# Forget gates worked out as rows, and the delta rule's last sum as two products of high and low parts

## The chip, the cores and the metric

The kernel runs on one core of a Trainium2 chip. The metric is device time in microseconds (us) of one execution, the median of several. PE is TensorE (matrix products), DVE VectorE, ACT ScalarE, POOL GpSimd, SP the engine that issues most transfers.

## The reference, cut to what matters

Two blocks stand one behind the other; 512 positions, 1024 channels. In the first block a projection feeds a stick-breaking attention (8 heads) and a gated delta rule (4 heads of 128), and the delta rule takes its decay and its weight per position from eight narrow columns of the projection:

```python
g = (-jnp.exp(a_log) * jax.nn.softplus(gdn_a + dt_bias)).transpose(0, 2, 1)
beta = jax.nn.sigmoid(gdn_b).transpose(0, 2, 1)
o_g = gated_delta_rule_chunked(q_g, k_g, v_g, g, beta)   # cumulative sums of g inside a chunk
o_g = merge_heads(rms_norm(o_g, gdn_norm_w)) * jax.nn.silu(gdn_gate)
```

The "last sum" is the one in that `rms_norm`: the squares of a head's 128 outputs, added over the head dimension. The second block has an attention whose forget gate is also made of eight narrow columns: the log of a sigmoid of column plus bias, and its running sum along the 512 positions.

## The kernel before, in words

Most of the work is dense products of 128 x 512. A float32 operand is kept as a high and a low part in a fast form (f32r), and a product is three f32r products (high x high, high x low, low x high). A slab of weights of 128 x 1024 is loaded by SP, cast to its high part by ACT (`split`, L1286), and its low part is taken by POOL (L2538, raw minus high). A tile of 24 products follows (`Tall`, L497). Everything smaller is put between those products by hand: `tiles.to(n)` runs the big products up to number n, then the small PE instructions of the next line come. So the order on PE is fixed by these numbers, and each engine runs its own list in order, held by semaphores.

**Opening.** The eight narrow columns of the first block are one narrow product over hT (its result is 64 rows x 512 in bank 5, high part's rows 0 to 7 and low part's rows 32 to 39 of the weights). Before the change DVE copies that (L1976), PE turns it into columns (`narrow_rows`, L562, at place 112), and the gates are worked out on tiles of 128 positions x 16 (sp_z, gates). Three fp32 products (L598, at place 142) with the matrices `upper`, `after` and `ones` make the running sums, and L610 and L614 the same sums along a row for the first head group; the sums for the others go through memory (`g_sums`, `g_all`). `least` (L1950) and `times` (L1954) are steps of the convolution's SiLU on q, k and v of the delta rule (tiles g, shown also as X, XT, PP, tmp).

**Delta rule.** Four head groups i = 0 to 3, the first three each beside eight tiles of the projection (192 products, places 0 to 192), the last beside the merge tiles. In group i the order at the end is: `delta_from_state` (L689, L691) and `delta_chunk` (L696, L698) for chunks 1 to 3, then `delta_o_sum` (L704): ACT squares the outputs (L1457), DVE adds a term (L2109, into tmp), PE multiplies by a matrix of ones, ACT takes logarithm and exponential (L1461, L1463), DVE scales (L2111, L2113), and only then a convolution step (L1954) can finish kT of the next group, which PE transposes (`delta_k_rows`, L623, at place 4 of the next group). The stick-breaking attention runs between (stick_weights copies L1498, products L753).

**Second block.** The narrow product's result is turned into columns (L562 again, f_sums), a running sum is made by products with `upper` and `ones` (L976, L978), turned back (L982), written to memory in four transfers (`cums`) and read back into rows.

Of the kernel before, what the change touches and what calls it, by code (L numbers as in the profile page):

```python
# [12 lines left out]
P = 128  # L13
# [79 lines left out]
class Memory:  # L93


    def __init__(self, nc):
# [76 lines left out]
        self.g_rows = at("g_rows", r4 + 30 * KB, [16, P])  # L173
# [18 lines left out]
        self.gbuf = [take(f"g{n}", [P, T]) for n in range(16)]  # L192
        self.diag, self.diag_inv = (take(name, [P, P]) for name in ("diag", "diag_inv"))
# [23 lines left out]
        self.f_sums = at("f_sums", once, [64, T])  # L217
        self.cumT = self.f_sums[0:32, 0:P]
# [27 lines left out]
def delta_done(i):  # L246
    return 5 + 4 * (i - 1) if i else 0
# [108 lines left out]
def sync_program(nc, t, out, m, s):  # L356
# [28 lines left out]
    for n in range(32):  # L385
# [12 lines left out]
        if n == 15:  # L398
            sp.wait_ge(s.cols, 3)
            sp.dma_start(m.g_sums.rearrange("h (c p) -> (h c) p", p=P), m.g_rows).then_inc(s.g_out, 16)  # L400
        if n == 16:
            sp.wait_ge(s.g_out, 16)
            for h in range(1, 4):
                sp.dma_start(m.g_all[:, h, :], m.g_sums[h].partition_broadcast(P)).then_inc(s.g_out, 16)
        if n == 3:
# [32 lines left out]
    def sums_for(i):  # L438
        if i == 0:
            sp.wait_ge(s.cum_out, 16 * NT)  # L440
        if i > 1:
            sp.wait_ge(s.f_dve[0], 16 * (i - 2) + 13)
            sp.wait_ge(s.f_dve[1], 16 * (i - 2) + 13)
        sp.dma_start(m.cum[:, 2 * (i % 2):2 * (i % 2) + 2, :], m.cums[2 * i:2 * i + 2, :].partition_broadcast(P)).then_inc(s.f_c[i % 2], 16)

    for n in range(24):
        i, c = divmod(n, 6)
        tall(SLABS_B + n, w2, w2, B_COLS[c] + i * P, 4)
        if n == 10:
            sp.wait_ge(s.small_dve, 30)  # L450
            for j in range(NT):
                sp.dma_start(chunk(m.cums, j), m.cumT[8 * j:8 * j + 8, :]).then_inc(s.cum_out, 16)
        if n == 11:
            sums_for(0)
            sums_for(1)
        if n == 20:
            sums_for(2)
# [19 lines left out]
def tensor_program(nc, m, s):  # L477
# [82 lines left out]
    def narrow_rows(sums, acc):  # L560
        for j in range(NT):
            p = pe.matmul(acc[:, j * 8:(j + 1) * 8], sums[:, j * P:(j + 1) * P], mat["eye32"][0:64, 0:8], start=True, stop=True)  # L562
        return p


# [192 lines left out]
    for i in range(3):  # L758
# [5 lines left out]
        if i == 0:  # L764
            tiles.to(20)
            delta_decay_first()
            delta_gate_rows()
# [39 lines left out]
        tiles.to(153)  # L807
        delta_from_state(i, 1)
        tiles.to(155)
        delta_chunk(i, 1)  # L810
        tiles.to(158)
        delta_from_state(i, 2)
        tiles.to(160)
# [3 lines left out]
        tiles.to(162)  # L817
        delta_chunk(i, 3)
        tiles.to(172)
# [62 lines left out]
    tiles.to(227)  # L882
# [85 lines left out]
    pe.wait_ge(s.small_dve, 24)  # L968
    narrow(m.wf_s, banks[2]).then_inc(s.small_pe, 1)
    tiles.to(109)  # L970
    pe.wait_ge(s.small_dve, 26)
    narrow_rows(m.f_sums, banks[6]).then_inc(s.small_pe, 1)
    tiles.to(124)
    pe.wait_ge(s.small_dve, 28)
    cum = banks[7][:, 0:32].rearrange("p (t h) -> p t h", t=4)
    pe.matmul(cum, mat["upper"], m.fl, start=True, stop=True)  # L976
    for j in range(1, NT):
        p = pe.matmul(cum[:, j:NT, :], mat["ones"], m.fl[:, 0:NT - j, :], start=False, stop=True, skip_group_check=True)  # L978
    p.then_inc(s.small_pe, 1)
    tiles.to(129)  # L980
    pe.wait_ge(s.small_dve, 29)
    pe.transpose(banks[7][0:32, P:2 * P], m.stat[:, 0:32], ident).then_inc(s.small_pe, 1)  # L982
# [9 lines left out]
    def diff_v_rows(i, pair):  # L992
        if i:
            pe.wait_ge(s.d_mix, i)
        else:
            pe.wait_ge(s.small_dve, 30)
# [280 lines left out]
def scalar_program(nc, t, m, s):  # L1277
# [112 lines left out]
    def delta_q_square(i):  # L1390
        if i:
            act.wait_ge(s.o_dve, 4 * (i - 1) + 2)
# [27 lines left out]
    act.wait_ge(s.small_dve, 13)  # L1420
    act.activation(m.sp_e, m.sp_z, ACT.Abs).then_inc(s.small_act, 1)
    exponential(tmp, s.q_dve, 1, s.q_sig)
    act.wait_ge(s.small_act, 3)
    act.activation(m.sp_e, m.sp_e, ACT.Exp, scale=-1.0).then_inc(s.small_act, 1)
    act.wait_ge(s.small_act, 4)
    act.activation(m.sp_e, m.sp_e, ACT.Ln, bias=m.one_c).then_inc(s.small_act, 1)
    act.activation(m.ea, m.alog, ACT.Exp).then_inc(s.small_act, 1)
    exponential(XT, s.k_dve, 1, s.k_sig)
    act.activation(m.be, m.ab[:, :, 4:8], ACT.Exp, scale=-1.0).then_inc(s.small_act, 1)
# [4 lines left out]
    act.wait_ge(s.small_pe, 3)  # L1434
    gb = banks[7].rearrange("p (a n) -> p a n", a=8)
    act.copy(m.gcum, gb[:, 0, 0:16].rearrange("p (h c) -> p h c", h=4))
    for n in range(3):
        act.activation(m.gates[:, :, 2 + n, :], gb[:, n, 0:16].rearrange("p (h c) -> p h c", h=4), ACT.Exp).then_inc(s.small_act, 1)

    def delta_decay(i):  # L1440
        act.wait_ge(s.decay_diff, 2 * i + 2)
        act.activation(misc, m.g_all[:, i, :] if i else banks[7], ACT.Exp).then_inc(s.decay_exp, 1)
# [11 lines left out]
    def delta_out(i, slab=None):  # L1454
        act.wait_ge(s.o_dve, 4 * i + 1)
        act.wait_ge(s.state, 7 * i + 6)
        act.activation(banks[6], X, ACT.Square).then_inc(s.o_act, 1)  # L1457
        if slab is not None:
            split(slab)
        act.wait_ge(s.o_sum, i + 1)  # L1460
        act.activation(tmp, banks[5], ACT.Ln, bias=m.eps_q, scale=1.0 / P).then_inc(s.o_act, 1)  # L1461
        act.wait_ge(s.o_act, 4 * i + 2)
        act.activation(tmp, tmp, ACT.Exp, scale=-0.5).then_inc(s.o_act, 1)  # L1463

    def delta_out_high(i):
        act.wait_ge(s.o_dve, 4 * i + 4)
# [46 lines left out]
    for i in range(3):  # L1513
# [88 lines left out]
    merge_tile(8)  # L1602
    delta_out(i)
# [80 lines left out]
    fe = m.stat[:, 32:64].rearrange("p (t h) -> p t h", t=4)  # L1684
    fz = m.stat[:, 0:32].rearrange("p (t h) -> p t h", t=4)
    split(SLABS_B + 6)
    act.wait_ge(s.small_dve, 27)
    log_of_sigmoid(fe, fz, s.small_act, 11)
# [207 lines left out]
def vector_program(nc, t, m, s):  # L1896
# [59 lines left out]

    dve.wait_ge(s.small_act, 1)
    dve.tensor_tensor(m.wab_s[:, :, 32:40], m.wab.rearrange("p (k n) -> p k n", k=8), m.wab_s[:, :, 0:8].bitcast(F32), ALU.subtract).then_inc(s.small_dve, 1)
    dve.wait_ge(s.mats_in, 16)
    dve.wait_ge(s.small_in, 16 * 10)  # L1960
    dve.tensor_copy(m.ident_b, ident).then_inc(s.small_dve, 1)
# [14 lines left out]
    dve.tensor_copy(m.ab_sums, banks[5][0:64, :]).then_inc(s.small_dve, 1)  # L1976
# [714 lines left out]
```

## Time and profile before

| what | value |
|---|---|
| median of 3 executions | 1083.72 us (1083.15 to 1084.33) |
| the profiled execution | 1083.16 us, its span 1081.8 us |
| busy | PE 1070.8, ACT 561.7, DVE 541.1, POOL 434.3 us |
| granted clock | 0.999 |

The span is the time from the first to the last instruction; busy times are parts of it. PE's idle time, the difference of the first two PE numbers, is about 11 us.

### The profile page before, as it was taken

The numbers are of one execution on the slowest core, as the hardware profiler recorded it, in microseconds if no ns is written. First come the engines' busy times: TensorE is split into PE (matmuls) and PEld (weight loads), VectorE is DVE, ScalarE is ACT, GpSimd is POOL, SyncE is SP. The second block draws the span as 40 slices with busy tenths as digits, with TensorE's granted clock in tenths as the row PEclk, the third lists the DMA queues.
The fourth block names the chain that finished last, engine by engine and source line by source line (L and its number), as shares of the span: only waits on it lengthen the run. The fifth ranks groups of instructions, "written<-read, shape, count | busy, mean of one in ns | idle before, by whom it ended". The sixth has DMA issues, their size and how long they took to land.

```text
span 1081.8 us, 14710 instructions
## 1 busy us (share of the span) xinstructions
PE 1070.8 (99%) x5619; PEld 878.9 (81%) x5619; DVE 541.1 (50%) x1130; ACT 561.7 (52%) x1042; POOL 434.3 (40%) x232
## 2 busy tenths in 40 slices
PE   8999999999999999999999999999999999999998
PEld 7887778787887888898878787789888888888886
DVE  3749799787865234052545455444111115444444
ACT  6546767767777743263566566554222224333333
POOL 3334342343523544553232333344444446444441
PEclk9999999999999999999999999999999999999999
DMA  9134131221322333722322221322333333322212
GB/s 261 48 98 118 53 82 43 60 78 40 98 59 60 98 98 101 230 78 63 98 79 79 59 98 41 97 79 84 109 91 100 95 99 126 112 95 97 96 50 78
DMA packets 141040, 98.02 MB, mean 91 GB/s; under 512 B 9101, under 2 KB 125226, under 8 KB 140970
## 3 DMA queue, kind: packets, MB, share of 16 engines
q1 hardware_dynamic: 139240, 95.83, 29.6%
q10 hardware_dynamic: 1730, 1.25, 0.4%
q8 instruction: 45, 0.74, 0.3%
q14 instruction: 25, 0.20, 0.1%
HBM read 94.93 MB, written 2.91 MB: 90 GB/s over the span
## 4 chain that ended last, share of the span: by engine, by line
PE 92%; DVE 5%; issue 1%; ACT 1%; DMA 0%; POOL 0%; SPq 0%; ACTq 0%; DVEq 0%
PE bank L497 30%; PE bank L1241 14%; PE bank L1259 14%; PE bank L548 5%; PE bank L928 4%; PE bank L902 4%; PE bank L912 4%; PE bank L1272 2%; DVE g L1946 1%; PE bank L753 1%; PE bank L1087 1%; PE bank L1049 1%; PE bank L1069 1%; PE bank L1076 1%; PE bank L727 1%
## 5 line engine op out<-in xcount | busy, mean ns | idle before, releaser
L2538 POOL TENSOR_TENSOR ring<-raw_ring,ring 128x1024 fp32r<-128x1024 f32 x159 | 389.4, 2453 | 559.2 <-ACT ring L1286 559.2
L497 PE MATMUL bank<-hT,ring 128*128 128x512 f32 x1536 | 392.0, 401 | 0.1
L497 PEld LDWEIGHTS bank<-hT,ring 128*128 128x128 f32 x1536 | 277.6, 188 | 56.0 <-issue 4.2
L1286 ACT CAST ring<-raw_ring 128x1024 fp32r<-128x1024 f32 x160 | 167.2, 1047 | 109.2 <-PE bank L1259 88.8
L1241 PE MATMUL bank<-hT,ring 128*128 128x512 f32 x672 | 152.5, 389 | 0.0
L1259 PE MATMUL bank<-ring,ring_u 128*128 128x512 f32 x672 | 152.5, 389 | 0.0
L1259 PEld LDWEIGHTS bank<-ring,ring_u 128*128 128x128 f32 x672 | 126.2, 188 | 26.2
L1241 PEld LDWEIGHTS bank<-hT,ring 128*128 128x128 f32 x672 | 126.1, 188 | 26.1
L2513 DVE TENSOR_TENSOR ring_u<-u,ring_u 128x1024 fp32r<-128x1024 f32 x32 | 80.7, 2529 | 73.8 <-ACT ring_u L1859 73.8
L2518 DVE TENSOR_TENSOR u<-u 128x512 f32<-128x512 f32 x32 | 22.9, 714 | 138.8 <-ACT u L1866 138.8
L1866 ACT ACTIVATE u<-bank 128x512 f32<-128x512 f32 x32 | 19.1, 598 | 114.8 <-PE bank L1241 108.3
L548 PE MATMUL bank<-hT,ring 128*128 128x256 f32 x480 | 59.1, 284 | 1.6 <-DVE hT L1911 1.6
L548 PEld LDWEIGHTS bank<-hT,ring 128*128 128x128 f32 x480 | 58.3, 192 | 2.2 <-issue 1.6
L1859 ACT CAST ring_u<-u 128x1024 fp32r<-128x1024 f32 x32 | 33.5, 1046 | 4.1 <-PE bank L1259 3.4
L2285 DVE TENSOR_TENSOR bank<-bank,post 128x512 f32<-128x512 f32 x24 | 15.7, 692 | 38.8 <-ACT norm_scratch L1620 38.8
L2140 DVE TENSOR_TENSOR_SCAN s<-s,s 128x128 f32<-128x128 f32 (+3 forms) x32 | 30.1, 990 | 0.0
L1911 DVE SCALAR_TENSOR_TENSOR hT<-bank,colp,hT 128x256 fp32r<-128x256 f32 x48 | 19.4, 476 | 21.2 <-ACT hT L1296 21.2
L1946 DVE SCALAR_TENSOR_TENSOR g<-cin,colp,g 128x512 f32<-128x512 f32 x36 | 29.1, 808 | 1.3
L1620 ACT ACTIVATE norm_scratch<-bank 128x512 f32<-128x512 f32 x24 | 14.2, 605 | 27.0 <-PE bank L928 13.5
L1744 ACT ACTIVATE b<-b,stat 128x128 f32<-128x128 f32 (+3 forms) x32 | 17.9, 561 | 19.3 <-DVE stat L2397 19.3
L2543 POOL TENSOR_SCALAR stat<-stat 128x1 f32<-128x1 f32 (+1 forms) x24 | 6.3, 262 | 52.1 <-ACT b L1734 22.4
L912 PE MATMUL bank<-ring,mix 128*128 128x512 f32 x96 | 26.6, 409 | 0.0
(306 smaller groups left out, 1456.1 us busy)
## 6 DMA issues: line engine op xcount, KB each, us to landing
raw_ring<-in_w_in SPq DMA_DIRECT2D x144, 256.0 KB, 3.2
raw_ring<-in_w_up SPq DMA_DIRECT2D x64, 256.0 KB, 3.2
raw_ring<-in_w_down SPq DMA_DIRECT2D x64, 256.0 KB, 2.7
raw_ring<-in_w_out SPq DMA_DIRECT2D x32, 256.0 KB, 2.8
x<-in_x SPq DMA_DIRECT2D x8, 512.0 KB, 5.7
raw_ring<-in_w_branch_sb SPq DMA_DIRECT2D x8, 256.0 KB, 2.7
raw_ring<-in_w_branch_gdn SPq DMA_DIRECT2D x8, 256.0 KB, 3.1
cum<-cums SPq DMA_DIRECT2D x4, 512.0 KB, 5.1
```

The source lines that it names most:

```text
L497: p = pe.matmul(bank, m.slab_k8(n % 4)[:, a, k, :], m.hT[:, b, k, :], start=term == 0, stop=term == 23)
L548: p = pe.matmul(bank[:, f], m.slab_k8(n % 4)[:, a, k, :], m.hT[:, b, k, f], start=k == 0 and part == 0, stop=k == 7 and part == 2)
L902: p = pe.matmul(bank, m.slab_k8(n % 4)[:, a, k0 + k, :], src[:, b, k, :], start=k == 0 and part == 0, stop=k == 3 and part == 2)
L912: p = pe.matmul(banks[half_banks[j]], src[:, a, kk + kl, j * P:(j + 1) * P], w[:, b, kl, :], start=first and kl == 0 and part == 0, stop=l ...
L928: p = pe.matmul(banks[half_banks[j]], src[:, a, 2 * q + kl, j * P:(j + 1) * P], w[:, b, kl, :], start=q == 0 and kl == 0 and part == 0, st ...
L1241: p = pe.matmul(banks[c % 2], m.slab_k8(n % 4)[:, a, k, :], m.hT[:, b, k, :], start=k == 0 and part == 0, stop=k == 7 and part == 2)
L1259: p = pe.matmul(banks[hb[j]], xs[:, a, kl, j * P:(j + 1) * P], w[:, b, kl, :], start=c == 0 and kl == 0 and part == 0, stop=half == 0 and ...
L1286: act.copy(m.ring[:, q, 0, :], m.raw_ring[:, q, :]).then_inc(s.slab_hi[q], 1)
L1859: act.copy(m.ring_u[:, q, 0, :], m.u[:, k0:k0 + 2, :].rearrange("p a b -> p (a b)")).then_inc(s.u_hi[q], 1)
L1946: dve.scalar_tensor_tensor(dst, m.cin[:, n, j:j + T], m.conv_col[:, n, j, i:i + 1], dst, ALU.mult, ALU.add).then_inc(s.conv, 1)
L2513: dve.tensor_tensor(m.ring_u[:, q, 1, :], m.u[:, k0:k0 + 2, :].rearrange("p a b -> p (a b)"), m.ring_u[:, q, 0, :].bitcast(F32), ALU.subtr ...
L2538: pool.tensor_tensor(m.ring[:, q, 1, :], m.raw_ring[:, q, :], m.ring[:, q, 0, :].bitcast(F32), ALU.subtract).then_inc(s.slab_lo[q], 1)
```

## The change

It has two parts.

**Gates as rows.** In the first block the narrow result stays as it is, four rows of 512 positions. DVE adds high and low parts (g_low, g_tr), ACT takes absolute value, exponential and logarithm on 4 x 512, DVE makes the running sums by a scan along each chunk of 128 (L1964), scales them (L1968), and writes the differences to the chunk's end and the chunk's sum beside them (L1972, L1973). Four PE transpositions at place 142 turn these rows to columns. L562, L598, L610 and L614 go, as does a POOL operation; SP writes the rows to memory six slabs earlier and reads back all four heads. In the second block one scan of 8 x 512 replaces L976, L978 and L982.

**The last sum.** tmp is split into sum_hi (ACT, L1422) and sum_lo (DVE, tmp minus sum_hi), both f32r, and each is multiplied by a matrix of ones, one product behind the other into the same bank. Its place moves from 172 to 183 in groups 0 to 2 and from 227 to 236 in the last; `delta_from_state` and `delta_chunk` of chunks 1 to 3 move three places.

```diff
@@ PE, opening
-    tiles.to(112)
-    pe.wait_ge(s.small_dve, 9)
-    narrow_rows(m.ab_sums, banks[6]).then_inc(s.small_pe, 1)
     tiles.to(142)
     pe.wait_ge(s.small_dve, 17)
-    gb = banks[7].rearrange("p (a n) -> p a n", a=8)
-    for n, name in enumerate(("upper", "after", "ones")):
-        p = pe.matmul(gb[:, n, 0:16].rearrange("p (h c) -> p h c", h=4), mat[name], m.gates[:, :, 0, :], start=True, stop=True)
+    for c in range(4):
+        p = pe.transpose(banks[7][:, c * P:c * P + 68], chunk(m.g_tr, c), ident[0:68, 0:68])
     p.then_inc(s.small_pe, 1)
@@ PE, last sum
     def delta_o_sum(i):
-        pe.wait_ge(s.o_dve, 4 * i + 2)
-        pe.matmul(banks[5], mat["ones"], tmp, start=True, stop=True).then_inc(s.o_sum, 1)
+        pe.wait_ge(s.o_act, 5 * i + 2)
+        pe.matmul(banks[5], m.ones_r, m.sum_hi, start=True, stop=False)
+        pe.wait_ge(s.o_dve, 5 * i + 3)
+        pe.matmul(banks[5], m.ones_r, m.sum_lo, start=False, stop=True).then_inc(s.o_sum, 1)
@@ PE, places in groups 0 to 2
-        tiles.to(153)
+        tiles.to(156)
         delta_from_state(i, 1)
...
-        tiles.to(172)
+        tiles.to(183)
         delta_o_sum(i)
@@ PE, places in group 3
-    tiles.to(227)
+    tiles.to(236)
     delta_o_sum(i)
@@ ACT
-    def delta_out(i, slab=None):
-        act.wait_ge(s.o_dve, 4 * i + 1)
+    def delta_squares(i, slab=None):
+        act.wait_ge(s.o_dve, 5 * i + 1)
         act.wait_ge(s.state, 7 * i + 6)
         act.activation(banks[6], X, ACT.Square).then_inc(s.o_act, 1)
         if slab is not None:
             split(slab)
+        act.wait_ge(s.o_dve, 5 * i + 2)
+        act.copy(m.sum_hi, tmp).then_inc(s.o_act, 1)
@@ DVE, opening
-    dve.tensor_copy(m.ab_sums, banks[5][0:64, :]).then_inc(s.small_dve, 1)
+    dve.tensor_copy(m.g_low, banks[5][32:40, :]).then_inc(s.small_dve, 1)
...
+    dve.tensor_tensor(m.g_tr[0:8, :], banks[5][0:8, :], m.g_low, ALU.add).then_inc(s.small_dve, 1)
...
+    dve.tensor_scalar(m.g_pos, m.g_tr[0:4, :], m.dt_col, 0.0, ALU.add, ALU.max).then_inc(s.small_dve, 1)
...
+    for c in range(4):
+        p = dve.tensor_tensor_scan(chunk(m.g_soft, c), chunk(m.g_log, c), chunk(m.g_pos, c), 0.0, ALU.add, ALU.add)
...
+    dve.tensor_scalar(m.g_tr[0:4, :], m.g_soft, m.ea_col, -1.0, ALU.mult, ALU.mult).then_inc(s.small_dve, 1)
...
+    dve.tensor_tensor(v4(m.g_tr[32:36, :]), g_whole, g_cum, ALU.subtract).then_inc(s.small_dve, 1)
+    dve.tensor_copy(v4(m.g_tr[64:68, :]), g_whole).then_inc(s.small_dve, 1)
@@ DVE, last sum
+        dve.wait_ge(s.o_dve, 5 * i + 2)
+        dve.wait_ge(s.o_act, 5 * i + 2)
+        dve.tensor_tensor(m.sum_lo, tmp, m.sum_hi.bitcast(F32), ALU.subtract).then_inc(s.o_dve, 1)
@@ DVE, second block
+    dve.scalar_tensor_tensor(m.f_z, banks[2][0:8, :], m.bf_col, m.f_low, ALU.add, ALU.add).then_inc(s.small_dve, 1)
...
+    dve.tensor_tensor_scan(m.f_z, m.f_log, m.f_low, 0.0, ALU.add, ALU.add).then_inc(s.small_dve, 1)
```

The order on PE at the end of group 0, before: L704 is the fp32 sum (of g_113, which is tmp), L623 the transpositions of kT (g_100) for the next group.

```order
L497 MATMUL bank<-hT,ring 128x512 x10
L704 MATMUL bank<-g_113,consts 128x512
L497 MATMUL bank<-hT,ring 128x512 x24
L623 MATMUL bank<-consts,g_100 128x128 x4
L497 MATMUL bank<-hT,ring 128x512 x10
```

The same place on PE in the changed kernel (big products are L494 there, the transpositions L599):

```order
L494 MATMUL bank<-hT,ring 128x512 x18
L680 MATMUL bank<-sum_hi,ones_r 128x512
L682 MATMUL bank<-sum_lo,ones_r 128x512
L494 MATMUL bank<-hT,ring 128x512 x13
L599 MATMUL bank<-consts,g_100 128x128 x4
```

Between the sum and the transpositions stand 13 big products where 24 stood. ACT at the same place in the changed kernel (L1418 the square, L1247 the slab's cast, L1426 and L1428 logarithm and exponential):

```order
L1418 ACTIVATE bank<-g_109 128x512
L1247 CAST ring<-raw_ring 128x1024
L1422 CAST sum_hi<-g_113 128x512
L1322 COPY rawsb<-bank 128x512
L1426 ACTIVATE g_113<-bank,eps_q 128x512
L1428 ACTIVATE g_113<-g_113 128x512
L1432 CAST ogd<-g_109 128x512
```

The cast to sum_hi stands behind the slab's cast, and the tile copy L1322 now ahead of the logarithm. DVE in the opening, before (L1950 is `least`, L1954 `times`):

```order
L1976 COPY ab_sums<-bank 64x512
L1979 COPY far_row<-bank 4x384
L1981 TENSOR_TENSOR lam_c<-stat 128x1
L1950 SCALAR_TENSOR_TENSOR g_109<-g_111,g_109 128x512
L1984 TENSOR_SCALAR lam_c<-lam_c 128x1
L1986 COPY ab<-bank 128x32
L1988 TENSOR_TENSOR sp_z<-ab,dtb 128x16
L1950 SCALAR_TENSOR_TENSOR g_110<-g_100,g_110 128x512
```

And in the changed kernel (`least` is L1919):

```order
L1947 COPY g_low<-bank 8x512
L1950 TENSOR_TENSOR g_tr<-bank,g_low 8x512
L1953 COPY far_row<-bank 4x384
L1955 TENSOR_TENSOR lam_c<-stat 128x1
L1919 SCALAR_TENSOR_TENSOR g_109<-g_111,g_109 128x512
L1958 TENSOR_SCALAR lam_c<-lam_c 128x1
L1919 SCALAR_TENSOR_TENSOR g_110<-g_100,g_110 128x512
L1960 TENSOR_SCALAR g_pos<-g_tr,dt_col 4x512
L1964 SCALAR_TENSOR_TENSOR g_soft<-g_log,g_pos 4x128 x4
L1968 TENSOR_SCALAR g_tr<-g_soft,ea_col 4x512
L1972 TENSOR_TENSOR g_tr<-g_tr 4x512
L1973 COPY g_tr<-g_tr 4x512
```

The whole chain that makes g_tr now stands on DVE ahead of the three `times` operations, with both `least` operations inside it.

## Rows read from the trace of the kernel before

**Rows 1.** The page's busy times: us, share of the span, instructions.

```profile
PE 1070.8 (99%) x5619; PEld 878.9 (81%) x5619; DVE 541.1 (50%) x1130; ACT 561.7 (52%) x1042; POOL 434.3 (40%) x232
```

**Rows 2.** PE's waits: us in total, times, longest us.

```profile
PE bank L689 <- DVE g L2098: 0.8, 3, 0.3
```

**Rows 3.** PE's timeline, gates of both blocks: start us, us, instruction, count.

```profile
41.82 3.92 PE L497 MATMUL bank<-hT,ring 128*128 128x512 f32 x16
...
46.66 7.10 PE L497 MATMUL bank<-hT,ring 128*128 128x512 f32 x30
53.59 0.74 PE L598 MATMUL bank<-gates,consts 128*128 128x16 f32 x6
...
71.83 1.02 PE L610 MATMUL bank<-g,consts 128*128 128x512 f32 x2
...
502.56 2.68 PE L497 MATMUL bank<-hT,ring 128*128 128x512 f32 x11
...
506.16 3.70 PE L497 MATMUL bank<-hT,ring 128*128 128x512 f32 x15
...
511.78 3.92 PE L497 MATMUL bank<-hT,ring 128*128 128x512 f32 x16
```

**Rows 4.** PE's timeline, end of group 0.

```profile
127.68 2.57 PE L497 MATMUL bank<-hT,ring 128*128 128x512 f32 x10
130.09 1.10 PE L704 MATMUL bank<-g,consts 128*128 128x512 f32 x2
...
136.50 0.60 PE L623 MATMUL bank<-consts,g 128*128 128x128 f32 x4
136.85 2.54 PE L497 MATMUL bank<-hT,ring 128*128 128x512 f32 x10
```

**Rows 5.** Timeline of POOL and DVE, end of group 0.

```profile
130.34 2.39 POOL L2538 TENSOR_TENSOR ring<-raw_ring,ring 128x1024 fp32r<-128x1024 f32 x1 [2.77 <-ACT ring L1286]
...
134.02 0.68 DVE L1954 TENSOR_TENSOR g<-g,g 128x512 f32<-128x512 f32 x1
...
135.78 2.44 POOL L2538 TENSOR_TENSOR ring<-raw_ring,ring 128x1024 fp32r<-128x1024 f32 x1 [3.05 <-ACT ring L1286]
...
135.89 2.89 DVE L2117 TENSOR_TENSOR ogd<-g,ogd 128x512 fp32r<-128x512 f32 x1
```

**Rows 6.** Timeline of DVE and POOL, opening and two later stretches; last a scan's group.

```profile
43.78 0.68 DVE L1950 SCALAR_TENSOR_TENSOR g<-g,g 128x512 f32<-128x512 f32 x1
44.69 2.37 POOL L2538 TENSOR_TENSOR ring<-raw_ring,ring 128x1024 fp32r<-128x1024 f32 x1 [11.61 <-ACT ring L1286]
50.64 4.75 POOL L2538 TENSOR_TENSOR ring<-raw_ring,ring 128x1024 fp32r<-128x1024 f32 x2 [3.58 <-ACT ring L1286]
50.69 2.39 DVE L1998 SCALAR_TENSOR_TENSOR gates<-sp_z,ea 128x16 f32<-128x16 f32 x1
...
134.62 0.42 DVE L2127 TENSOR_SCALAR s<-rawsb 128x512 f32<-128x512 f32 x1
...
292.75 1.51 DVE L2127 TENSOR_SCALAR s<-rawsb 128x512 f32<-128x512 f32 x1
...
L2140 DVE TENSOR_TENSOR_SCAN s<-s,s 128x128 f32<-128x128 f32 x8 | 4.1, 513 | 0.0
```

**Rows 7.** Timeline of DVE and PE in group 1.

```profile
149.92 1.24 DVE L2040 TENSOR_TENSOR diag<-bank,g 32x128 f32<-32x128 f32 x4 [0.67 <-PE bank L642]
...
163.05 0.65 DVE L2076 TENSOR_TENSOR g<-bank,consts 128x512 f32<-128x512 f32 x1
...
164.21 1.00 PE L656 MATMUL bank<-g,g 128*128 128x64 f32 x8
```

**Rows 8.** Timeline of ACT and PE, end of group 3.

```profile
346.87 0.69 ACT L1461 ACTIVATE g<-bank,eps_q 128x512 f32<-128x512 f32 x1 [1.94 <-PE bank L704]
...
348.13 1.06 ACT L1498 COPY stick_wT<-bank 128x512 f32<-128x512 f32 x2
...
349.75 1.74 PE L753 MATMUL bank<-stick_wT,s 128*64 128x256 f32 x16
```

More of the change, by code:

```diff
@@ L192, in __init__ @@
         self.gbuf = [take(f"g{n}", [P, T]) for n in range(16)]
+        self.sum_hi, self.sum_lo = (at(name, off[0] - 16 * 2 * KB + n * 2 * KB, [P, T], F32R) for name, n in (("sum_hi", 5), ("sum_lo", 4)))
         self.diag, self.diag_inv = (take(name, [P, P]) for name in ("diag", "diag_inv"))
@@ L246, in delta_done @@
 def delta_done(i):
-    return 5 + 4 * (i - 1) if i else 0
+    return 4 * i
 def stick_place(i, h, t_):
@@ L397, in sync_program @@
         tall(SLABS_A + n, w1, w1, A_COLS[c] + i * P, 4)
[L398 to L401, printed above, removed]
+        if n == 9:
+            sp.wait_ge(s.small_dve, 15)
+            sp.dma_start(m.g_sums, m.g_tr[0:4, :]).then_inc(s.g_out, 16)
+        if n == 10:
             sp.wait_ge(s.g_out, 16)
-            for h in range(1, 4):
+            for h in range(4):
                 sp.dma_start(m.g_all[:, h, :], m.g_sums[h].partition_broadcast(P)).then_inc(s.g_out, 16)
@@ L449, in sync_program @@
         if n == 10:
-            sp.wait_ge(s.small_dve, 30)
-            for j in range(NT):
-                sp.dma_start(chunk(m.cums, j), m.cumT[8 * j:8 * j + 8, :]).then_inc(s.cum_out, 16)
+            sp.wait_ge(s.small_dve, 31)
+            sp.dma_start(m.cums, m.f_z).then_inc(s.cum_out, 16)
         if n == 11:
@@ L557, in narrow @@
         return p
[L560 to L563, printed above, removed]
     pe.wait_ge(s.w_zero, 2)
@@ L816, in tensor_program @@
         delta_from_state(i, 3)
-        tiles.to(162)
+        tiles.to(165)
         delta_chunk(i, 3)
-        tiles.to(172)
+        tiles.to(183)
         delta_o_sum(i)
@@ L967, in tensor_program @@
     tiles.to(98)
-    pe.wait_ge(s.small_dve, 24)
+    pe.wait_ge(s.small_dve, 26)
     narrow(m.wf_s, banks[2]).then_inc(s.small_pe, 1)
[L970 to L982, printed above, removed]
     tiles.rest()
@@ L1419, in scalar_program @@
     tile_a(3)
-    act.wait_ge(s.small_dve, 13)
-    act.activation(m.sp_e, m.sp_z, ACT.Abs).then_inc(s.small_act, 1)
-    exponential(tmp, s.q_dve, 1, s.q_sig)
[L1423 to L1427, printed above, removed]
+    act.wait_ge(s.small_dve, 10)
+    act.activation(m.g_log, m.g_tr[0:4, :], ACT.Abs, bias=m.dt_col).then_inc(s.small_act, 1)
+    act.wait_ge(s.small_act, 3)
+    act.activation(m.g_log, m.g_log, ACT.Exp, scale=-1.0).then_inc(s.small_act, 1)
+    act.wait_ge(s.small_act, 4)
+    act.activation(m.g_log, m.g_log, ACT.Ln, bias=m.one_c[0:4, :]).then_inc(s.small_act, 1)
+    act.activation(m.ea_col, m.alog_col, ACT.Exp).then_inc(s.small_act, 1)
+    exponential(tmp, s.q_dve, 1, s.q_sig)
     exponential(XT, s.k_dve, 1, s.k_sig)
-    act.activation(m.be, m.ab[:, :, 4:8], ACT.Exp, scale=-1.0).then_inc(s.small_act, 1)
     exponential(X, s.v_dve, 1, s.v_sig)
@@ L1433, in scalar_program @@
     tile_a(4, early=True)
-    act.wait_ge(s.small_pe, 3)
-    gb = banks[7].rearrange("p (a n) -> p a n", a=8)
-    act.copy(m.gcum, gb[:, 0, 0:16].rearrange("p (h c) -> p h c", h=4))
+    act.wait_ge(s.small_pe, 2)
+    gb = banks[7].rearrange("p (c n) -> p c n", c=4)
+    act.activation(m.be, gb[:, :, 4:8], ACT.Exp, scale=-1.0).then_inc(s.small_act, 1)
+    act.copy(m.gcum, gb[:, :, 0:4].rearrange("p c h -> p h c"))
     for n in range(3):
-        act.activation(m.gates[:, :, 2 + n, :], gb[:, n, 0:16].rearrange("p (h c) -> p h c", h=4), ACT.Exp).then_inc(s.small_act, 1)
+        act.activation(m.gates[:, :, 2 + n, :], gb[:, :, 32 * n:32 * n + 4].rearrange("p c h -> p h c"), ACT.Exp).then_inc(s.small_act, 1)
     def delta_decay(i):
         act.wait_ge(s.decay_diff, 2 * i + 2)
-        act.activation(misc, m.g_all[:, i, :] if i else banks[7], ACT.Exp).then_inc(s.decay_exp, 1)
+        act.activation(misc, m.g_all[:, i, :], ACT.Exp).then_inc(s.decay_exp, 1)
         act.activation(Cb, Cb, ACT.Exp, scale=-1.0).then_inc(s.decay_exp, 1)
@@ L1602, in scalar_program @@
     merge_tile(8)
+    delta_squares(i)
     delta_out(i)
@@ L1683, in scalar_program @@
         tile_b(g)
-    fe = m.stat[:, 32:64].rearrange("p (t h) -> p t h", t=4)
-    fz = m.stat[:, 0:32].rearrange("p (t h) -> p t h", t=4)
     split(SLABS_B + 6)
-    act.wait_ge(s.small_dve, 27)
-    log_of_sigmoid(fe, fz, s.small_act, 11)
+    act.wait_ge(s.small_dve, 29)
+    act.activation(m.f_log, m.f_z, ACT.Abs).then_inc(s.small_act, 1)
+    act.wait_ge(s.small_act, 12)
+    act.activation(m.f_log, m.f_log, ACT.Exp, scale=-1.0).then_inc(s.small_act, 1)
+    act.wait_ge(s.small_act, 13)
+    act.activation(m.f_log, m.f_log, ACT.Ln, bias=m.one_c[0:8, :]).then_inc(s.small_act, 1)
     tile_b(4, early=True)
@@ L1954, in times @@
         dve.tensor_tensor(dst, x, y, ALU.mult).then_inc(sem, 1)
+    dve.memset(m.g_tr, 0.0).then_inc(s.memsets, 1)
     dve.wait_ge(s.small_act, 1)
@@ L1960, in vector_program @@
     dve.wait_ge(s.small_in, 16 * 10)
+    dve.tensor_copy(m.ones_r, mat["ones"])
     dve.tensor_copy(m.ident_b, ident).then_inc(s.small_dve, 1)
```

132 lines of the change are left out of this document (54 added, 78 removed).

## Prediction

> **What bounds the kernel now.** I first read the busy shares: TensorE (PE) is busy 99% of the span, every other engine at most about half [rows 1]. So the time is PE's list of instructions plus its waits. The list of PE's waits comes next; the one that the change touches is the product L689 of the delta rule, which waits for VectorE (DVE) three times, 0.8 us in all, once for each head group i = 0, 1, 2 [rows 2]. Everything else in the three stages that the diff touches runs without a PE gap. The granted clock is 0.999 over the span, so no cost below comes from the clock. It follows that a PE instruction taken away gives its whole time back, that work on DVE, ScalarE (ACT) and GpSimd (POOL) is free as long as PE finds its operand ready, and that the question is where PE begins to wait. The span is 1081.8 us and the profiled execution took 1083.16, so 1.4 us lie around the span. That execution is 0.56 below the median of 1083.72; the sum below is made on 1083.16.
>
> The pitch of a big product is the unit: 30 of them go from 46.66 to 53.59, 0.231 us each [rows 3].
>
> **PE work that goes and comes.** The cost of a group is the distance between its neighbours less 0.231 for each big product between. First gate transposition (L562): 46.66 - 41.82 - 16 x 0.231 = 1.14. The three gate products L598: 0.74 busy. L610 with L614: 1.02 busy for L610, behind which L614 mostly hides. In the second block, L562: 506.16 - 502.56 - 11 x 0.231 = 1.06; L976, L978 and L982 together: 511.78 - 506.16 - 20 x 0.231 = 1.00. That is 4.96 removed [rows 3]. The four new 68-wide transpositions are like the four of L623, 0.35 from their start to the next product [rows 4]. Net **-4.6**. In the second block DVE and ACT work on 8 partitions by 512 columns in place of narrow tiles. Their chain of seven operations begins where the narrow product ends, near 502.6, and by operations of 0.5 to 0.7 us is done near 507; held once by POOL, near 510. The chain of before could not end ahead of the product L982 near 511.8, and the work behind it was not late, so I cost it at nothing; without the big products that cover it, it would be 4 to 7 us.
>
> The last sum of the delta rule: between 127.68 and 136.50 stand 34 big products and L704, 8.82 - 7.85 = 0.97 for the fp32 product [rows 4]. Two f32r products at the pitch are 0.46. **-0.5** for each of four groups, before waits.
>
> **The opening: g_tr against POOL.** The transpositions stand where L598 stood, at 53.59 less the 1.14 removed ahead of it: 52.45. What they now wait for is a DVE chain of eleven operations. On DVE the two operations on g_low and g_tr take the place of one copy, so least X starts 0.6 later than 43.78, at about 44.4, and ends at 45.0. Then least XT, an operation on two tiles in SBUF, is asked for while POOL splits a slab (44.69 to 47.06) [rows 6]. What happens to such a DVE operation is the disputed price of this change. Rows on it: L1998, with 16 columns, started beside a POOL split at 50.69 and took 2.39 us; L2117 was issued 0.11 us after POOL began at 135.78 and took 2.89, where the same kind of operation takes 0.68 with POOL idle [rows 5, 6]. Also L2127, one input in SBUF, takes 1.51 beside a split and 0.42 without [rows 6]. Lower bound: no hold, 0.68. Upper bound: held until POOL's operation is done and 0.55 us more (2.89 against 2.44, started 0.11 later). I take the upper one; these rows are the same tile shapes and the same POOL instruction. Then least XT ends at about 47.7, g_pos at 48.1, four scans at 0.5 each at 50.1 [rows 6], the scale at 50.4. ACT casts the next two slabs once its exponentials are done, so POOL's double split starts near 49.9 (50.64 before) and runs 4.75 us [rows 6]. The subtraction falls into its first half and is done near 52.9, the copy into its second half and done near 55.6. PE stands from 52.45 to about 55.6: **+3.2**. If the subtraction comes just ahead of POOL, or if the copy is not held, the stall is 53.35 - 52.45 = 0.9; if nothing is held the chain ends before 50 and costs nothing. Queued behind the subtraction on DVE are the products by the sigmoids and then the key path; they have slack of more than 10 us until L623 of i = 0.
>
> The Trainium skill (GPSIMD Engine Reference, 8. Key points) says that GpSimd shares its SBUF interfaces with VectorE and contends with VectorE instructions in a 2-port mode or with two SBUF inputs. The trace agrees for two inputs (2.89 against 0.68) and shows a one-input operation slowed too (1.51 against 0.42). Were only two-input operations held, the copy would run at once, the stall would be 0.9 and the whole sum 1084.9 in place of 1087.2.
>
> **Groups i = 0, 1, 2: the sum.** L689 stands three big products later, so its operand is there: -0.27 of idle by the waits, and 0.4 with the restart of the pipeline; I take **-0.4** [rows 2]. The sum stands 11 places later: 130.09 is where ten products after 127.68 lead, 11 x 0.231 on is 132.6, less 0.4 is 132.2. ACT makes sum_hi right behind the cast of a slab, and POOL's split of that slab starts when the cast is done, so both begin near 130.4: sum_hi is there at about 131.0 (0.6 for such a cast), the split runs 2.39 [rows 5]. DVE's sum_lo subtracts two SBUF tiles in just that window, so by the rows above it is ready at about 133.45. PE does the product with sum_hi (to 132.5) and then waits to about 133.6: **+1.2** with the semaphore. Bounds: 0 (not held) and 1.4. So each group is -0.4 - 0.5 + 1.2 = +0.3, three of them **+0.9**.
>
> **What is late next.** The end of the sum moves from 131.2 to about 133.9, 2.7 us. From the end of the sum to the end of L1954, which makes kT of the next group, is 3.5 us (131.2 to 134.70) [rows 5], so kT is ready at 137.4. PE's transpositions L623 stood at 136.50 and now come at 136.50 - 0.4 - 0.5 + 1.2 = 136.8 [rows 4]. PE waits 0.6 to 0.7 at i = 0 to 1 and at 1 to 2: **+1.4**. For i = 2 to 3 the next transpositions stand six products (1.4 us) later, no wait. Behind it, DVE is 2.7 late against PE's 1.1 late plus that 0.7; in i = 1 DVE has 0.67 us of idle time at L2040, and its tile for L656 was ready at 163.70 against the product at 164.21, 0.5 of slack [rows 7]. So 2.7 - 1.1 - 0.67 - 0.5 = 0.4 at least is paid once more, up to 2.4 where DVE's scans now fall beside POOL. Near the lower bound lie the groups where POOL is idle; I take 1.0 for i = 1 and i = 2, **+2.0**.
>
> **Group i = 3.** The sum stands nine places (2.08 us) later; ACT can begin its logarithm at about 348.4 in place of 346.87. Logarithm, exponential and the two copies L1498 took 349.19 - 346.87 = 2.3, so the copies end near 350.75. The product L753 that reads them stood at 349.75, now 349.25 [rows 8]. PE waits about 1.6; with -0.5, **+1.1**. Bounds 0.6 and 2.
>
> **Sum:** -4.6 + 3.2 + 0.9 + 1.4 + 2.0 + 1.1 = +4.0, 1083.16 + 4.0 = **1087.2 us**. A measurement of this kernel can tell about 0.2%, 2.2 us, from no change: within is 1081.6 to 1085.9.
>
> **The rivals.** (1) *The opening is held only in part.* The subtraction runs ahead of the double split, or the copy is not held. For it: the scans' end and POOL's start are within 0.5 us of each other; against it: the holds in the rows are nearly full ones, and a chain that ends sooner lets ACT cast, and POOL start, sooner too. Stall 0 to 0.9, everything else as forecast: 1084.0 to 1084.9. (2) *The other side: DVE is not held beside POOL.* Then the opening costs nothing, sum_lo is there at 131.8 ahead of PE, and only the late sum is paid: -4.6 - 3 x 0.9 + 1.4 + 2 x 0.3 + 1.1 = -4.2, **1079.0**. The 2.89 of L2117 speaks against it; for it speaks that a DVE operation already under way when POOL begins keeps its 0.7, so that half a microsecond can decide. It decides at sum_lo: 0.7 us long is this rival, over 2 us is my forecast. The point where the sum changes sign is 4 us of waits in place of 8. (3) *All waits are covered*, because kT and the stick weights come sooner than I work out: -4.6 - 2.7 - 0.5 = -7.8, **1075.4**. Against it speaks the simple arithmetic of 13 products between sum and transpositions (3.0 us) and a chain of 3.5. (4) *More holds*: DVE's scans beside POOL in i = 1, 2 (2.4 each) and the last gate scan held as well: 1091 and above.
>
> **How the numbers follow.** Forecast 0.52 (its own range 1085.9 to 1091), rival 1 0.20, rival 2 0.14, rival 3 0.07, rival 4 0.07. Faster: rivals 2 and 3 and a little of 1, less the part of 2 that ends within 0.2%, 0.22; within: rival 1 and the edges of its neighbours, 0.25; slower: 0.53. The range 1079.0 to 1091.0 leaves out rivals 3 and 4 and the lower half of rival 2, about 0.2.
>
> **What the profile after would show.** PE waits: the transpositions of g_tr for DVE (3.2), the second product of the sum for DVE's sum_lo (1.2, three times), L623's successor for DVE's kT (0.7, twice), the stick products of i = 3 for ACT (1.6), and no wait any more at L689. On DVE sum_lo of over 2 us beside a POOL split. Wrong I would be if the subtraction and the copy of g_tr end before 52.5, or sum_lo takes 0.7 us.

## The result and the profile after

The changed kernel takes 1089.67 us (median of 4 runs, 1089.52 to 1091.05) against 1083.61 before: 1.0060 of the time before, 95% interval 1.0048 to 1.0072. It is slower. The profiled execution took 1089.61 with a span of 1088.3, so 6.45 us more than the profiled one before; that difference is taken apart here.

The page's busy line of the changed kernel answers to [rows 1]:

```profile
PE 1068.3 (98%) x5589; PEld 876.7 (81%) x5589; DVE 557.9 (51%) x1139; ACT 565.3 (52%) x1046; POOL 435.1 (40%) x231
```

PE is busy 2.5 us less and the span is 6.5 longer, so 9.0 us more of waits. PE's list of waits after (us in total, times, longest) answers to [rows 2]; waits that before had too are left out:

```profile
PE bank L682 <- DVE sum_lo L2091: 3.1, 3, 1.1
PE bank L585 <- DVE g_tr L1973: 2.4, 1, 2.4
...
PE bank L731 <- ACT stick_wT L1463: 1.6, 1, 1.6
PE bank L632 <- DVE g L2055: 1.5, 2, 0.8
...
PE bank L599 <- DVE g L1923: 1.2, 2, 0.6
PE bank L494 <- POOL ring L2515: 0.6, 1, 0.6
```

The wait of 0.8 at the products of chunk 1 (L689 before, L665 now) is gone, and six others stand there. They are, in order, the split sum, the opening, the stick products of group 3, the first product of the levels (pairs of small products, L632 and L644, by which a group works out its inverse step by step; L632 is the successor of L656), the transpositions of kT (L599), and a slab.

Waits alone don't give the 6.45. Both kernels run the same 1536 big products (L497, now L494), so the start of the n-th one in the two timelines gives a ledger by tile. I read off at each 24th product by how much the changed kernel is behind:

| where | behind by, change | of it PE's wait |
|---|---|---|
| start of the big products | +0.14 | |
| opening, first tile: L562 gone, slab late | -0.50 | +0.55 |
| opening, tile with the transpositions | +2.36 | +2.37 |
| opening, the tile behind it | +1.63 | 0 |
| L610, L614 gone | -1.00 | 0 |
| groups 0 to 2, chunks 1 to 3, each | -0.56 | -0.27 |
| groups 0 to 2, the sum, each | +0.78 to +0.80 | +1.05 |
| kT of groups 1 and 2, each | +0.83 | +0.62 |
| levels of groups 1 and 2, each | +1.27 | +0.76 |
| group 3, all of it | +1.42 | +1.57 |
| second block, gates | -2.30 | 0 |

(Group 0 has -0.24 more near its first levels, and the rest of the ledger moves by less than 0.1 a tile.) A short wait costs 0.2 to 0.3 more than its length: the 0.62 at kT makes PE 0.83 later, and the 0.27 that is gone at chunk 1 gives 0.56 back. I call this the restart. One row has 1.63 us and no wait: the tile behind the opening's stall. The windows of that stretch (time, busy PE, PEld, DVE, ACT, POOL, granted clock, DMA share, GB/s) say what it is:

```profile
52.00:56.00 4.00, 1.63 (x8) 1.03 (x7) 3.90 (x4) 0.00 (x0) 2.86 (x2) 1.00 0.48 126
56.00:58.00 2.00, 2.00 (x11) 1.64 (x12) 2.00 (x5) 1.57 (x7) 0.00 (x0) 0.81 0.92 231
58.00:60.00 2.00, 2.00 (x6) 1.61 (x5) 1.86 (x5) 0.46 (x1) 1.47 (x1) 0.50 1.00 336
60.00:62.00 2.00, 2.00 (x9) 1.54 (x9) 1.46 (x1) 0.00 (x0) 1.17 (x1) 0.84 0.76 233
```

PE is busy all of 56 to 62, but at a clock of 0.81, 0.50 and 0.84: 0.50 is the lower of its two levels, 1.2 GHz, and only 6 products fall into the two microseconds from 58 on, where the kernel before has 11.

VectorE in the opening of the changed kernel answers to [rows 6]; first its timeline, then POOL's, then PE's:

```profile
44.59 0.67 DVE L1919 SCALAR_TENSOR_TENSOR g<-g,g 128x512 f32<-128x512 f32 x1
...
45.26 0.67 DVE L1919 SCALAR_TENSOR_TENSOR g<-g,g 128x512 f32<-128x512 f32 x1
45.86 2.61 DVE L1960 TENSOR_SCALAR g_pos<-g_tr,dt_col 4x512 f32<-4x512 f32 x1
48.50 1.36 DVE L1964 TENSOR_TENSOR_SCAN g_soft<-g_log,g_pos 4x128 f32<-4x128 f32 x4
49.97 2.67 DVE L1968 TENSOR_SCALAR g_tr<-g_soft,ea_col 4x512 f32<-4x512 f32 x1
52.67 2.73 DVE L1972 TENSOR_TENSOR g_tr<-g_tr 4x512 f32<-4x512 f32 x1
55.44 0.42 DVE L1973 COPY g_tr<-g_tr 4x512 f32<-4x512 f32 x1
```

```profile
44.84 3.35 POOL L2515 TENSOR_TENSOR ring<-raw_ring,ring 128x1024 fp32r<-128x1024 f32 x1 [11.50 <-ACT ring L1247]
49.95 4.91 POOL L2515 TENSOR_TENSOR ring<-raw_ring,ring 128x1024 fp32r<-128x1024 f32 x2 [1.77 <-ACT ring L1247]
```

```profile
55.91 0.46 PE L585 MATMUL bank<-consts,g_tr 68*128 68x68 f32 x4 [2.37 <-DVE g_tr L1973]
```

Three operations on four partitions take 2.6 to 2.7 us each, and each begins inside a POOL split and ends 0.2 to 0.6 us behind it. The copy, with POOL idle, takes 0.42. The end of group 0 answers to [rows 4, 5]; VectorE's rows, POOL's, PE's:

```profile
131.83 0.69 DVE L2088 TENSOR_TENSOR g<-bank,q_sq 128x512 f32<-128x512 f32 x1 [0.67 <-ACT bank L1418]
133.38 2.39 DVE L2091 TENSOR_TENSOR sum_lo<-g,sum_hi 128x512 fp32r<-128x512 f32 x1 [0.87 <-ACT sum_hi L1422]
```

```profile
132.84 2.38 POOL L2515 TENSOR_TENSOR ring<-raw_ring,ring 128x1024 fp32r<-128x1024 f32 x1 [2.77 <-ACT ring L1247]
```

```profile
134.38 0.39 PE L680 MATMUL bank<-sum_hi,ones_r 128*128 128x512 f32 x1
135.82 0.49 PE L682 MATMUL bank<-sum_lo,ones_r 128*128 128x512 f32 x1 [1.05 <-DVE sum_lo L2091]
...
139.88 0.66 PE L599 MATMUL bank<-consts,g 128*128 128x128 f32 x4 [0.62 <-DVE g L1923]
```

sum_lo is asked for 0.54 us after POOL's split began and is done 0.55 after the split is, at 135.77 against 135.22; PE waits 1.05 for it. Then kT is late by 0.62.

### The profile page after: what moved, and what is told of

The parts are those of the page before. It is cut to its first block, busy times and chain, and to the rows that moved or that the text cites. A ratio compares the mean times of both kernels' runs of the same rounds, so it can differ in the third digit from the quotient of the medians.

```text
span 1088.3 us, 14666 instructions
## 1 busy us (share of the span) xinstructions
PE 1068.3 (98%) x5589; PEld 876.7 (81%) x5589; DVE 557.9 (51%) x1139; ACT 565.3 (52%) x1046; POOL 435.1 (40%) x231
## 3 DMA queue, kind: packets, MB, share of 16 engines
q1 hardware_dynamic: 138912, 96.08, 30.1%
## 4 chain that ended last, share of the span: by engine, by line
PE 87%; DVE 8%; ACT 2%; issue 1%; DMA 0%; POOL 0%; SPq 0%; DVEq 0%; ACTq 0%
PE bank L494 26%; PE bank L1202 14%; PE bank L1220 14%; PE bank L545 4%; PE bank L902 4%; PE bank L876 4%; PE bank L886 4%; PE bank L1233 2%; PE bank L644 1%; PE bank L632 1%; PE bank L1048 1%; PE bank L1010 1%; PE bank L1030 1%; PE bank L1037 1%; PE bank L731 1%
## 5 line engine op out<-in xcount | busy, mean ns | idle before, releaser
L494 PE MATMUL bank<-hT,ring 128*128 128x512 f32 x1536 | 391.2, 401 | 0.6 <-POOL ring L2515 0.6
L494 PEld LDWEIGHTS bank<-hT,ring 128*128 128x128 f32 x1536 | 278.7, 189 | 55.6 <-issue 1.9
L1247 ACT CAST ring<-raw_ring 128x1024 fp32r<-128x1024 f32 x160 | 167.2, 1047 | 109.4 <-PE bank L1220 88.8
L1915 DVE SCALAR_TENSOR_TENSOR g<-cin,colp,g 128x512 f32<-128x512 f32 x36 | 29.1, 808 | 1.3
L2122 DVE TENSOR_TENSOR_SCAN s<-s,s 128x128 f32<-128x128 f32 (+3 forms) x32 | 29.1, 961 | 0.0
```

The source lines that it names most:

```text
L494: p = pe.matmul(bank, m.slab_k8(n % 4)[:, a, k, :], m.hT[:, b, k, :], start=term == 0, stop=term == 23)
L1247: act.copy(m.ring[:, q, 0, :], m.raw_ring[:, q, :]).then_inc(s.slab_hi[q], 1)
L1915: dve.scalar_tensor_tensor(dst, m.cin[:, n, j:j + T], m.conv_col[:, n, j, i:i + 1], dst, ALU.mult, ALU.add).then_inc(s.conv, 1)
```

## The experiments

The theory after the result: the gates' saving is real and is lost again in the opening, and the sum costs more than it saves because it makes the chain to the next group later. The opening's loss begins where VectorE meets a POOL split, and so does a part of the sum's. Rivals are named in each expectation.

**Each part alone.** e1 has the gates of the change and the sum, its places and ACT's order of before:

```diff
-        pe.matmul(banks[5], m.ones_r, m.sum_hi, start=True, stop=False)
...
+        pe.matmul(banks[5], mat["ones"], tmp, start=True, stop=True).then_inc(s.o_sum, 1)
...
-        tiles.to(183)
+        tiles.to(172)
```

> The changed gates of both blocks with the last sum, its places and its fp32 product as before. Theory (read from the two traces tile by tile): the removed PE work is worth 4.4 us, the opening costs 4.55 (0.55 waiting for a POOL split, 2.4 waiting for g_tr, 1.6 by the granted clock that is low behind that wait), so the sum is about 0: 1083.7 us. Rival: the gates are a plain gain and all of the loss comes from the sum: 1079.2 us.

Measured: 1083.2 us, 0.9996 of before (0.9987 to 1.0005). Its list of waits has the opening and nothing else that is new:

```profile
PE bank L585 <- DVE g_tr L1969: 2.3, 1, 2.3
...
PE bank L494 <- POOL ring L2508: 0.5, 1, 0.5
```

e2 has the sum of the change and the gates of before (the f32r ones take the room of the matrix `after` when that is no longer read).

> The last sum of the change (two f32r products, later places) with the gates of before. Theory: 0.7 for sum_lo against the cheaper product and L689's wait, 1.7 for kT, 2.5 for the wait that follows in groups 1 and 2, 1.5 in group 3, so plus 6.4: about 1090.0 us. Rival: the waits of groups 0 to 3 come from the gates, which start the delta rule late, and the sum alone costs under 2 us: at most 1085.5.

Measured: 1090.26 us, 1.0060 (1.0045 to 1.0075). The waits stand there as in the changed kernel:

```profile
PE bank L708 <- DVE sum_lo L2123: 3.2, 3, 1.1
...
PE bank L757 <- ACT stick_wT L1506: 1.6, 1, 1.6
PE bank L658 <- DVE g L2087: 1.6, 2, 0.8
...
PE bank L625 <- DVE g L1964: 1.2, 2, 0.6
```

So the parts add up (-0.5 and +6.6 for +6.1), and the whole of the loss is the sum's; the gates are no gain as they stand.

**Is VectorE held by POOL?** e3 takes POOL out of the way of g_tr and leaves VectorE's operations as they are:

```diff
     for n in range(2, 10):
+        if n == 6:
+            pool.wait_ge(s.small_dve, 17)
         split(n)
```

> The changed kernel with one more wait: POOL's split of slab 6 starts only when g_tr is complete. Theory (a VectorE operation on SBUF tiles is held while a POOL operation runs): the scale, the subtraction and the copy of g_tr take 0.4 to 0.7 us each instead of 2.7, g_tr is there at about 51.5, PE does not wait at the transpositions and its clock stays, minus 4.2: 1085.4 us. Rival (these operations are slow by themselves, being 4 partitions wide, or because of transfers): they stay at 2.7 us, POOL is later too, 1089.6 us or more.

Measured: 1086.06 us, 1.0024 (1.0015 to 1.0034), 3.6 less than the changed kernel. The same three operations:

```profile
49.92 0.48 DVE L1968 TENSOR_SCALAR g_tr<-g_soft,ea_col 4x512 f32<-4x512 f32 x1
50.43 0.68 DVE L1972 TENSOR_TENSOR g_tr<-g_tr 4x512 f32<-4x512 f32 x1
51.14 0.42 DVE L1973 COPY g_tr<-g_tr 4x512 f32<-4x512 f32 x1
```

2.67 and 2.73 have become 0.48 and 0.68 with the operands unchanged, so the length was POOL's; the copy, 0.42 in both, had run with POOL idle. The granted clock stays at 1.00, and 1.51 us of the tile behind the transpositions came back with the 2.04 of the waits. A wait of 0.33 for a slab is the price, which I had not counted.

e4 moves sum_hi ahead of the slab's cast on ACT, which makes POOL's split later than sum_lo:

```diff
         act.activation(banks[6], X, ACT.Square).then_inc(s.o_act, 1)
+        act.wait_ge(s.o_dve, 5 * i + 2)
+        act.copy(m.sum_hi, tmp).then_inc(s.o_act, 1)
         if slab is not None:
             split(slab)
-        act.wait_ge(s.o_dve, 5 * i + 2)
-        act.copy(m.sum_hi, tmp).then_inc(s.o_act, 1)
```

> The changed kernel with ACT making sum_hi ahead of the slab's cast in groups 0 to 2, so that VectorE's sum_lo starts before POOL's split. Theory: sum_lo takes 0.7 instead of 2.4 us, PE's wait of 1.05 with 0.2 behind it goes three times, minus 3.8; the wait for kT stays, since the chain from the sum's end to kT against 13 products is unchanged: 1085.8 us. Rival: the cast that comes 0.8 later makes PE wait for a slab, or sum_lo stays long because of its own operands: 1089 us or more.

Measured: 1086.22 us, 1.0019 (1.0009 to 1.0028). VectorE's row and the wait for kT that stays:

```profile
133.52 0.69 DVE L2091 TENSOR_TENSOR sum_lo<-g,sum_hi 128x512 fp32r<-128x512 f32 x1 [0.76 <-ACT sum_hi L1420]
```

```profile
138.83 0.66 PE L599 MATMUL bank<-consts,g 128*128 128x128 f32 x4 [0.59 <-DVE g L1923]
```

sum_lo is 0.69 us long, PE doesn't wait for it, and the ledger gives back 1.27 in each of the three groups: 1.05 of wait and 0.23 behind it. The wait for kT is unchanged, as expected.

**What lowers the clock behind the stall?** e5 puts ten products into the idle time ahead of the transpositions:

```diff
     tiles.to(142)
+    for _ in range(10):
+        pe.matmul(banks[6], zeros[:, 0:P], zeros, start=True, stop=True)
     pe.wait_ge(s.small_dve, 17)
```

> The changed kernel with ten f32r products of 128x512 on operands at hand, into a bank that nothing reads then, in front of PE's wait for g_tr: 2.3 us of added work in the 2.4 us of idle time. Theory (the clock goes to its lower level because PE idled there): the wait shrinks to about 0.1 us, the granted clock stays at its upper level behind it, and the kernel gets faster by 1.6 although PE does more: 1088.0 us. Rival (the pitch of 0.427 us behind the wait comes from the transfers, busy 90% and more there, or from the transpositions): it stays, 1089.7 us.

Measured: 1089.04 us, 1.0048 (1.0033 to 1.0063), less of a gain in the medians than expected, 0.6. The profiled execution shows one reason: from 12 to 18 us its granted clock is 0.87, 0.50 and 0.77, where the changed kernel's is 1.00, and so the first big product comes 1.05 us later, ahead of anything edited. Of the four executions three have a mean clock of 0.997; the one at 1.000 took 1087.93, as forecast. The tile behind the transpositions takes 1.64 less. The windows there:

```profile
56.00:58.00 2.00, 1.87 (x11) 1.30 (x10) 1.94 (x4) 0.51 (x6) 0.00 (x0) 1.00 0.90 258
58.00:60.00 2.00, 2.00 (x10) 1.67 (x9) 1.86 (x8) 1.52 (x2) 0.40 (x1) 1.00 0.89 271
```

The transfers are nearly as dense (0.90 and 0.89 of the DMA engines, where 0.92 and 1.00 stood), the transpositions are the same, and the clock is 1.00. The other profiles agree: e1 and e4, which keep the stall, have 0.50 behind it too, and none of those without it has a lower clock there. So the clock's fall goes with PE's idle time ahead of it, and a stall of 2.4 us cost 4.0 in these profiles.

It need not cost that in every execution. One of ten of e1 took 1081.64 us at a mean clock of 0.999, the others 1082.93 or more at 0.998 or less; two of ten of e4 took 1083.99 and 1084.27 at 1.000, the others 1085.85 or more at 0.998 or less. By these means the clock did not fall there, though the kernel is the same; no trace of those three is kept.

**What can be kept.** e6 is e1 with e3's wait.

> The gates of the change alone (sum as before) with POOL's split of slab 6 behind g_tr. Theory: the removed PE work of 4.4 us is left, less 0.3 for a slab: 1083.2 - 3.6 = 1079.6 us. Rival: the delta rule that now starts earlier or later meets another wait and gives a part back: 1081.5 us or more.

Measured: 1079.86 us, 0.9967 (0.9954 to 0.9980). e7 moves in it chunks 1 to 3 and the fp32 sum three places later (156 to 165, and 175); e10 two places (155 to 164, and 174).

> The former (gates alone, POOL's split of slab 6 behind g_tr) with the products of chunks 1 to 3 three places later, as in the change, and the fp32 sum three places later too (175, in group 3 still 227). Theory: L689's wait of 0.27 and as much behind it go in three groups, and kT has over a microsecond of slack, so minus 1.7: 1077.9 us. Rival: the later sum is paid at kT or in the levels of the next group: 1079.6 us or more.

> The gates of the change with POOL's split of slab 6 behind g_tr, products of chunks 1 to 3 two places later than before and the fp32 sum at 174. Theory: the wait of 0.27 at L689 and the 0.28 behind it go in three groups, and the sum is 0.46 later against a slack of 0.5 at L632, which three places (0.69) overran: minus 1.7, 1078.2 us. Rival: any lateness of the sum is paid at once in the next group: 1079.9 us, as with three places.

e7 measured 1079.86 us, 0.9965 (0.9952 to 0.9978): nothing over e6 in the median. By the ledger it gains 0.55 in each of groups 0 to 2 and pays 0.70 at the levels of groups 1 and 2, where its list has a new wait at L632:

```profile
PE bank L632 <- DVE g L2051: 0.4, 2, 0.2
```

e10 measured 1079.26 us, 0.9963 (0.9949 to 0.9977), the fastest of all. That wait is gone, though 0.46 are still paid there in each of groups 1 and 2 without a wait on the list, as much as a group gains; that is nearer to the rival than to the theory. I expected 1.7 of gain and the ledger shows 0.5. By the intervals e6, e7 and e10 can't be told apart.

**Can the split sum be saved?** e8 is the changed kernel with the orders of e3 and e4, and in group 3 ACT's stick copies ahead of the logarithm:

```diff
     delta_squares(i)
-    delta_out(i)
     stick_weights(i, 2)
+    delta_out(i)
     delta_out_high(i)
```

> The changed kernel with three orders altered: POOL's split of slab 6 behind g_tr, sum_hi ahead of the slab's cast in groups 0 to 2, and in group 3 ACT's copies of the stick weights ahead of the logarithm. Theory, as a sum of single prices: 1089.7 - 3.6 - 3.5 - 1.8 = 1080.8 us; what is left over the gates alone is the late kT (0.8 twice) and the wait behind it (1.3 twice), less the cheaper product. Rival: the fixes overlap, since each only moves the same lateness on: 1083 us or more.

Measured: 1081.36 us, 0.9983 (0.9973 to 0.9992). The first two fixes gave what they gave alone. The third gave 0.8 by the ledger in place of 1.8, because the lateness moved on: the stick products go without a wait, and the next big product waits for a bank that VectorE empties behind the late scaling:

```profile
352.47 3.91 PE L494 MATMUL bank<-hT,ring 128*128 128x512 f32 x16 [1.06 <-DVE sig_gd L1919]
```

e9 sets the sum in e8 to places 181 and 233.

> The changed kernel with the three altered orders and the split sum at the earliest places at which sum_lo is ready: 181 in groups 0 to 2, 233 in group 3. Theory (kT, the wait behind it and group 3 are late by the places of the sum): two places are 0.46 us at kT and 0.46 at L632 in two groups, three places 0.7 in group 3, so minus 2.5 from 1081.4: 1078.9 us. Rival (these waits hang on something else, such as the tile copy now ahead of the logarithm): no change, 1081.4 us.

Measured: 1080.70 us, 0.9975 (0.9964 to 0.9985). Group 3 gave its 0.7, groups 0 to 2 nothing. The reason stands in VectorE's rows, first e8's and then e9's, and in POOL's of e9:

```profile
133.08 0.75 DVE L2093 SCALAR_TENSOR_TENSOR g<-g,colp,g 128x512 f32<-128x512 f32 x1 [2.49 <-ACT g L1428]
```

```profile
132.54 1.17 DVE L2093 SCALAR_TENSOR_TENSOR g<-g,colp,g 128x512 f32<-128x512 f32 x1 [2.02 <-ACT g L1428]
```

```profile
130.76 2.40 POOL L2515 TENSOR_TENSOR ring<-raw_ring,ring 128x1024 fp32r<-128x1024 f32 x1 [4.15 <-ACT ring L1247]
```

The scaling is asked for 0.5 us sooner and is held until POOL's split is over (133.16), so it ends at 133.7 instead of 133.8. Group 1 shows the same (1.17 against 0.75). Neither theory of that run had this. The tile copy that the rival names is not the cause in e8: ACT stands idle for 0.46 us between it and the logarithm.

So no run takes away the waits at kT and L632 while the sum is split. That they come from the late place of the sum is worked out (a chain of 3.5 us against 13 products of 0.231), not shown by a run. The split sum at its best, e9, is 0.8 us above the gates alone (e6) in the medians, and the intervals overlap: no run shows a gain from it.

## Why the prediction was right, and where it was off

The kernel is slower, by 6.06 us in the medians where +3.5 was forecast, and inside the range; on the profiled executions it is +6.45 where the sum says +4.0. The largest miss is the opening, where the prediction let no cost come from the clock. Step by step:

- **PE work of the gates**, -4.6: the ledger has -1.05, -1.00 and -2.30. The transpositions take 0.27 from their start (55.91) to the next product (56.18), L598 took 0.59 (53.59 to 54.18), so it is -4.7 (the last 0.3 stands inside the ledger's +2.36, beside a restart). The -0.24 of group 0 comes on top and was not in the forecast.
- **The opening**, +3.2: VectorE was held by POOL as forecast, and the price was off. The ledger has 2.37 for g_tr, 0.55 for the slab and 1.63 behind. The chain ended at 55.86, forecast 55.6, but not by the holds I named: three were counted and three came, only one of them the same, so that the end fits is in part luck. Least XT was not held: it began at 45.26, inside the split, and took 0.67, and it was that split that took 3.35 instead of 2.37. The copy was not held either. The held ones were g_pos, the scale and the subtraction. The term that failed is the stall's price: I took it as the stall alone, and set the clock's cost at nothing because the kernel before has 0.999. It left out the 1.63 of the clock behind the stall (e5) and the 0.55 that PE waits for the slab. The wait itself was 0.8 shorter than forecast, in the main since the slab's lateness delays PE too.
- **Groups 0 to 2, the sum**, +0.9: -0.56 and +0.79 are +0.23 each, +0.7. The wait for sum_lo was 1.05 (forecast 1.2).
- **kT**, +1.4: 0.83 twice, 1.7; the wait was 0.62 (forecast 0.6 to 0.7), and PE's restart behind it costs 0.2, a share I had given only to L689.
- **The wait behind kT**, +2.0: 1.27 twice, 2.5. It stands at L632 in both groups. There is less slack than the 0.5 in the forecast's sum: in e7 three places later and in e10 two are paid there with 0.70 and 0.46.
- **Group 3**, +1.1: +1.4. The copies' wait was 1.57 (forecast 1.6); the rest is small changes in the tiles ahead.
- **The second block at nothing**: no wait stands there.

Two readings in the prediction are wrong without moving its sum. The 1.51 of L2127 is not beside a split: POOL runs L2598 there (128x512, from 292.24, 1.74 us), and the operation ends 0.28 behind that one. And "4 us of waits in place of 8" counts net terms: PE's waits in the forecast add up to 11.8 us, and its sum changes sign at 7.8.

Rivals 2 and 3 fell with the waits (VectorE not held; everything covered): sum_lo took 2.39 us. Rival 1 fell too, the subtraction was held in full. Rival 4 fell with the scans: the four of g_tr took 1.36 together, and the 32 beside the stick-breaking attention took 29.1 us in all, 30.1 before.

The Trainium skill (GPSIMD Engine Reference, 8. Key points) has VectorE and GpSimd contend at shared SBUF interfaces, for operations in a 2-port mode and for those with two SBUF inputs. The trace agrees for two inputs (the subtraction 2.73 against 0.68 in e3). The one-input scale was held as long (2.67 against 0.48); no run here shows whether it ran in a 2-port mode.

## What to carry to other kernels

Before an operation is added to VectorE, look at what POOL does in that window: by these runs 0.5 to 0.7 us there became 2.4 to 2.7, and a change of order on ACT or POOL undid it. A product that becomes cheaper by splitting its operand (0.5 us here) is paid with two more operations in front of it and a later end, and on a chain that another group waits for that was several times the gain: the split sum alone cost 6.6 us net (e2). On an engine that bounds the kernel, a stall's price may be more than its length, so look at the granted clock behind it.

## What the runs showed of the hardware that I had not expected

In the profiles, a PE stall of 2.37 us was followed by a granted clock down to 0.50, and cost 1.63 us more; with products in place of the idle time it stayed at 1.00 (e5). Contention ran both ways: of two VectorE operations issued one behind the other, the first just before a POOL split began (44.59 against 44.84 in the changed kernel) and the second inside it (45.26), both took 0.67 us, and that split took 3.35 us instead of 2.37.
